# Recurrent tiles of a two-headed encoder layer: turns and router products of the last tile moved behind the state rows of this one

## The chip, the cores and the metric

One core of a Trainium2 chip runs the whole program. Times are device microseconds of one execution; the kernel before takes 1397.92 us (median of 3 runs, 1395.27 to 1398.96). The engines are named as the profile names them: PE is TensorE (matrix multiply), PEld its loads of weights, DVE is VectorE, ACT is ScalarE, POOL is GpSimd, SP issues DMAs.

## What is computed

One layer for 1024 prompt tokens and 64 sample tokens with a model width of 1024. A projection feeds two recurrences: RWKV-7 (8 heads of 64) and GLA (4 heads, key 64, value 128). Their normalised outputs go through one output projection and a gated residual; then the rows are normalised again and go to a router and 16 experts:

```
x = x + gt1 * (concat(y_rwkv, y_gla) @ w_out)
h = rmsnorm(x, norm2_g) * (1 + sc2) + sh2
lg = h @ w_router_group + b_router_group      # 4 groups, the best one is taken
le = h @ w_router_expert + b_router_expert    # 16 experts, the best 2 of the 4 in that group
out = sum over the 2 chosen experts of weight * swiglu(h)
```

The change touches the router's products (`lg`, `le`), the choice, and the order in which the RWKV output rows Y are summed.

## The kernel before

The program has three stages one after the other: the projection with its features (to about 447 us), the recurrences (447 to 886 us) and the experts. The change is in the second. It has nine tiles: n = 0 is the sample's 64 tokens, n = 1 to 8 are the prompt's, 128 tokens each. Every engine has a function `front(n, ...)` that writes out its own work for tile n by hand; nothing schedules it, each engine runs its list in order and waits on counting semaphores (`w(engine, name, count)`). Work on the *outputs* of a tile (norms, output projection, residual, router) is done one tile later, inside the `front` of the next one: `back(n0, n)` holds these steps and `behind("...")` puts them into PE's list. So "tile n" below means the front of n with the back of the tile ahead of it (n0 = n counts the tile whose output is worked on).

What PE does in one tile of the prompt, in order: turns of the features (`tb`, `tv`, `tgv`, `tk`, `tki`, L1653) between the two levels of a triangular inverse (`level`, `product`, L1678) and the means and variances of the last tile's output (`mu` L1687, `var` L1701, `gvar` L1695); four score products (L1661, `att` L1856) that alternate with the output projection of the last tile (`wo`, L1714). Then comes the part that is changed:

- G, 8 state products and 16 of MT with V (L1956, L1960), into bank 6; ACT copies it to `Gn`.
- `ht0`, `ht1` (L1731): 8 turns of `h2`, the normalised rows of the last tile, into banks 7 and 1; ACT copies them to `h2T`. They wait for `h2_made`, which DVE sets at the end of a chain: output projection, two gated adds (L2336, L2339), ACT's sum of squares and root (L2133 to L2113), two passes over 1024 columns (L2347, L2349).
- the GLA rows of heads 0 and 1 (L1967, L1969), SA = the inverse times Gn (L1984, bank 6, needs ACT's `G_read`), `rt` (L1741, the router's products, bank 7, copied by ACT as `parts`), the GLA rows of heads 2 and 3, `rt_fold` (L1748, sums the four parts, bank 7; DVE adds the bias, L2369, and chooses the experts, `select`, L2509 to L2531).
- the state update SU (L1997, L1998), then Y in bank 7: from the state (L2012), from V with RKT (L2017), from SA with RBT (L2017).
- the first inverse product of the next tile (`product`, banks 0 and 1).

In the code of before, PE's list reads there:

```
mm.then_inc(sg("G_done"), 1)
behind("ht0", "ht1")
...
gla_rows((0, 1))
...
mm.then_inc(sg("SA_done"), 1)
behind("rt")
gla_rows((2, 3)).then_inc(sg("O_done"), 1)
behind("rt_fold")
```

DVE takes the logits (`rt`, L2369) ahead of `spread` (the next tile's diagonal blocks, L2411 and L2414), then `select`, then the state's sum. After the last tile a short tail does the back of tile 8.

## Time and profile before

| what | value |
|---|---|
| runs | 1395.27, 1397.92, 1398.96 us |
| the profiled execution | 1394.45 us, of which the trace spans 1392.6 us |
| PE busy, share of the span | 1303.4 us, 94% |
| DVE, ACT, POOL busy | 532.1, 359.0, 294.6 us |
| mean granted clock of PE | 0.974 |

The profiled execution is 3.5 us below the median of the runs and just below the fastest of them. A busy share says how long an engine had an instruction in it, not what bounds the time; what bounds a stage is read from the idle time ahead of PE's instructions there, and from the engine that ended it. The granted clock is 1.00 where PE runs at 2.4 GHz and 0.50 at 1.2 GHz.

### The profile page before, as it was taken

To read this page: it belongs to the slowest core of one execution; us is meant where nothing else is said; L and a number is where in the kernel's file an instruction comes from. 1 tells how busy PE (TensorE), PEld (TensorE's weight loads), DVE (VectorE), ACT (ScalarE), POOL (GpSimd) and SP (SyncE) were. 2 spreads that over 40 slices of the span, in tenths; PEclk is the share of its full clock that TensorE was granted. 3 is DMA by queue.
4 is the path that set the end of the run, shared out by engine and by line. 5 is a ranking of instruction groups with operands and counts; after the bars stand their busy time and mean duration, and the time that the engine had idled before them with its cause. 6 is when DMAs were issued, how large, how long until landed. Compare 5 with 4: busy or idle time off the path is not lost. (4 is left out here: it accounts for less than half of the span.)

```text
span 1392.6 us, 25836 instructions
## 1 busy us (share of the span) xinstructions
PE 1303.4 (94%) x10655; PEld 993.3 (71%) x10655; DVE 532.1 (38%) x946; ACT 359.0 (26%) x701; POOL 294.6 (21%) x559
## 2 busy tenths in 40 slices
PE   6899999999999969999999998589999999999985
PEld 4677777777778846766676665588778878887842
DVE  4665555564352435544554453620000010000028
ACT  6341313131333323523353322111111011111113
POOL 4523232323341143123212300010000000000043
PEclk8999999999999999999999999789999999999988
DMA  9525362636231935443344301597799988898663
GB/s 355 161 93 191 125 223 93 223 113 231 69 108 59 292 91 126 112 128 79 90 111 128 83 2 54 214 387 289 263 378 376 396 335 313 300 349 325 224 250 155
DMA packets 194591, 274.88 MB, mean 197 GB/s; under 512 B 44240, under 2 KB 114958, under 8 KB 194472
## 3 DMA queue, kind: packets, MB, share of 16 engines
q1 hardware_dynamic: 170024, 222.02, 47.6%
q0 software_dynamic: 12464, 40.40, 7.5%
q10 hardware_dynamic: 11984, 10.76, 2.3%
q8 instruction: 88, 1.44, 0.4%
q14 instruction: 31, 0.25, 0.1%
HBM read 215.60 MB, written 57.54 MB: 196 GB/s over the span
## 5 line engine op out<-in xcount | busy, mean ns | idle before, releaser
L2888 PEld LDWEIGHTS banks<-moe_xT,moe_shared 128*128 128x128 f32 x2048 | 259.5, 191 | 8.9 <-issue 7.8
L2888 PE MATMUL banks<-moe_xT,moe_shared 128*128 128x128 f32 (+4 forms) x2048 | 262.2, 290 | 0.8 <-ACT moe_xT L3014 0.8
L825 PE MATMUL banks<-xT,w_pair 128*128 128x272 f32 x576 | 136.3, 393 | 1.9 <-ACT sig_w L972 1.9
L825 PEld LDWEIGHTS banks<-xT,w_pair 128*128 128x128 f32 x576 | 109.0, 190 | 26.4 <-issue 3.1
L1714 PE MATMUL banks<-mixer_w_out,mixer_yT 128*128 128x512 f32 x256 | 119.5, 611 | 3.8 <-DVE mixer_yT L2327 3.2
L2919 PE MATMUL banks<-moe_shared,moe_hid 128*128 128x512 f32 x256 | 112.5, 592 | 0.0
L3250 DVE TENSOR_TENSOR moe_hid<-moe_sil,banks 128x256 f32<-128x256 f32 (+4 forms) x16 | 7.4, 461 | 241.8 <-PE banks L2888 241.8
L825 PE MATMUL banks<-T,S 128*128 128x272 f32 x384 | 91.9, 392 | 0.0
L1714 PEld LDWEIGHTS banks<-mixer_w_out,mixer_yT 128*128 128x128 f32 x256 | 46.8, 192 | 55.4 <-issue 48.5
L2919 PEld LDWEIGHTS banks<-moe_shared,moe_hid 128*128 128x128 f32 x256 | 47.4, 190 | 53.6 <-issue 53.6
L825 PEld LDWEIGHTS banks<-T,S 128*128 128x128 f32 x384 | 73.0, 190 | 15.0
L2086 POOL TENSOR_TENSOR mixer_LTm<-mixer_LT,level 128x256 f32<-128x256 f32 (+1 forms) x36 | 26.4, 763 | 219.8 <-ACT mixer_LTo L2178 219.8
L2795 POOL DMA_INDIRECT moe_shared<-moe_input,moe_plan_token x19 | 18.3, 962 | 237.9 <-PE banks L2873 217.2
L3255 DVE TENSOR_TENSOR moe_hid<-moe_sil,banks 128x256 f32<-128x256 f32 (+4 forms) x16 | 7.4, 460 | 121.2 <-PE banks L2888 121.2
L825 PE MATMUL banks<-T,w_pair 128*128 128x272 f32 x192 | 46.0, 392 | 0.0
L825 PE MATMUL banks<-xT,S 128*128 128x272 f32 x192 | 46.0, 392 | 0.0
L3046 ACT COPY moe_yrow<-banks 128x512 f32<-128x512 f32 x32 | 18.8, 586 | 100.7 <-PE banks L2919 100.7
L180 PE MATMUL banks<-ident 128*128 128x128 f32 x308 | 41.4, 293 | 1.5 <-issue 1.5
L180 PEld LDWEIGHTS banks<-ident 128*128 128x128 f32 x308 | 39.1, 207 | 4.3 <-issue 3.7
L825 PEld LDWEIGHTS banks<-T,w_pair 128*128 128x128 f32 x192 | 36.5, 190 | 7.5
L825 PEld LDWEIGHTS banks<-xT,S 128*128 128x128 f32 x192 | 36.5, 190 | 7.5
L2999 PE MATMUL banks<-moe_shared,moe_scratch 128*128 128x512 f32 (+1 forms) x72 | 37.0, 673 | 3.8 <-DMA moe_shared<-expert_rows,slots 2.5
(509 smaller groups left out, 2016.3 us busy)
## 6 DMA issues: line engine op xcount, KB each, us to landing
moe_shared<-w_expert_gate SPq DMA_DIRECT2D x16, 2048.0 KB, 9.5
moe_shared<-w_expert_up SPq DMA_DIRECT2D x16, 2048.0 KB, 13.3
moe_shared<-w_expert_down SPq DMA_DIRECT2D x16, 2048.0 KB, 11.3
feats<-w_ada SPq DMA_DIRECT2D x8, 2048.0 KB, 7.6
w_pair<-w_in SPq DMA_DIRECT2D x24, 512.0 KB, 5.0
wada<-w_ada SPq DMA_DIRECT2D x4, 2048.0 KB, 23.5
expert_rows<-moe_xTo SPq DMA_DIRECT2D x16, 512.0 KB, 13.8
expert_rows<-moe_yrow ACTq DMA_DIRECT2D x15, 512.0 KB, 6.5
```

Of the source, the lines that this page charges most:

```text
L180: pe.matmul(bank[:, 0:P], ident[:, :], ident[:, :], start=True, stop=True)
L825: mm = pe.matmul(banks[:, 512 * (2 * g + h):512 * (2 * g + h) + CH], w[:, q, :], tokens[:, q, CH * h:CH * h + CH], start=begins and q == 0 ...
L1714: mm = pe.matmul(psum[4 - 2 * half][:, :], yT[:, q, :], w_out[:, q, 512 * half:512 * half + 512], start=begins and q == 4 * part, stop=end ...
L2086: nc.gpsimd.tensor_tensor(LTm[0:m, k - 4, g, :, :], LT[0:m, g, :, :], over4(c["level"][0:m, k - 4, :]), ALU.mult).then_inc(sg(f"LTm{g}_mad ...
L2795: pool.indirect_dma_start(out=xg[:, i % 2, :], out_offset=None, in_=d["h2"], in_offset=bass.IndirectOffsetOnAxis(ap=plan_token[:, col:col ...
L2888: mm = pe.matmul(bank[:, i * n:(i + 1) * n], wt[:, p % 2, q, (t0 + i) * P:(t0 + i + 1) * P], xT[:, p % 2, q, 0:n], start=q == 0, stop=q == ...
L2919: mm = pe.matmul(psum[5 + h][:, :], hid[:, q, 0:S_MAIN], wd[:, u, q, 512 * h:512 * h + 512], start=q == 0, stop=q == DE // P - 1)
L2999: mm = pe.matmul(pair(i)[0:m, 512 * h:512 * h + 512], diag[0:m, n, k, 0:m], y[n][0:m, 512 * h:512 * h + 512], start=k == 0, stop=k == 1)
L3046: nc.scalar.copy(yrow[:, u, 512 * h:512 * h + 512], psum[5 + h][:, :]).then_inc(sg("y_read"), 1)
L3250: V.tensor_tensor(hid[:, 0:2, 0:n], sil[:, 0:2, 0:n], halves(psum[1], p), ALU.mult).then_inc(sg("hid_made"), 1)
L3255: V.tensor_tensor(hid[:, 2:4, 0:n], sil[:, 2:4, 0:n], halves(psum[7], p), ALU.mult).then_inc(sg("hid_made"), 1)
```

## The change

The turns of `h2` go from behind G to behind SU, into bank 4 (first half) where they were in bank 7; `ht1` stays in bank 1. Y's first two sums (state, V) go ahead of SU, the third stays behind the turns. The router's products go behind the next tile's first inverse product, into columns 256 to 383 of bank 5; the fold goes into the next tile, behind `mu`, into columns 384 to 403 of bank 5. ACT copies the turns behind the squares of the GLA output and the parts at the end of the tile. DVE takes the logits behind the next tile's mean and chooses experts one tile later; the last two choices are in the tail. No operation is added or taken away.

```diff
-                        elif half == 0:
-                            w(pe, "ATT1_read", n + 1)
-                        else:
+                        elif half:
                             w(pe, "XX1_made", 3 * n + 3)
                         w(pe, "h2_made", n0)
-                        b_ = psum[(0 if tail else 7, 1)[half]]
+                        b_ = psum[(0 if tail else 4, 1)[half]]
...
                     w(pe, "ht1_read", n0)
+                    w(pe, "rt_read", n0 - 1)
...
-                            mm = pe.matmul(psum[7][32 * r:32 * r + 32, lanes(n0)], wr[:, 4 * q + r, :], h2T[:, 4 * q + r, lanes(n0)], start=q == 0, stop=q == 1)
+                            mm = pe.matmul(psum[5][32 * r:32 * r + 32, 256:256 + (DEC if n0 == 1 else P)], wr[:, 4 * q + r, :], h2T[:, 4 * q + r, lanes(n0)], start=q == 0, stop=q == 1)
...
-                    pe.matmul(psum[7][0:m, P:P + NG + NE], parts[:, 0:m], fold[:, :], start=True, stop=True).then_inc(sg("rt_done"), 1)
+                    pe.matmul(psum[5][0:m, 384:384 + NG + NE], parts[:, 0:m], fold[:, :], start=True, stop=True).then_inc(sg("rt_done"), 1)
...
+                        if k == 4 and g == 1:
+                            w(pe, "rt_read", n0 - 1)
...
                     behind("mu")
+                    if n > 1:
+                        back(n0 - 1, n)["rt_fold"]()
                     level(4)
...
                 mm.then_inc(sg("G_done"), 1)
-                behind("ht0", "ht1")
...
                 mm.then_inc(sg("SA_done"), 1)
-                behind("rt")
                 gla_rows((2, 3)).then_inc(sg("O_done"), 1)
-                behind("rt_fold")
...
+                for j in range(NJ):
+                    for v in (FIRST, SECOND):
+                        pe.matmul(psum[7][v, P * j:P * j + m], Ss[:, j, v], fR[:, j, 0:m], start=j == 0, stop=True, skip_group_check=j > 0)
...
+                rows_of_Y(tV, RKT)
...
                 if n == NP:
                     back(NT, n)["gvar"]()
...
+                behind("ht0", "ht1")
                 for g in range(2):
                     w(pe, f"RBT{g}_read", n1)
...
-                w(pe, "rt_read", n0)
...
+                rows_of_Y(SA, RBT).then_inc(sg("Y_done"), 1)
                 if m_next:
+                    product(n + 1, 4, 0, m_next)
                     w(pe, "ht1_read", n0)
-                    for g in range(2):
-                        product(n + 1, 4, g, m_next)
+                    product(n + 1, 4, 1, m_next)
+                behind("rt")
...
@@ ACT
                 take(psum[6][0:m, :], Gn[0:m, :], "G", None, -1.0)
-                if n == 1:
-                    ht_sample()
-                elif not first:
-                    ht(0)
-                    ht(1)
                 take(psum[6][0:m, :], SA[0:m, :], "SA", "Y_done")
-                first or rt()
...
                 if n == NP:
                     back(NT, P)[1]()
+                if n == 1:
+                    ht_sample()
+                elif not first:
+                    ht(0)
+                    ht(1)
                 w(act, "yr_made", n0)
                 take(psum[7][:, :].rearrange("p (a b) -> p a b", a=4)[:, :, 0:m], Ys[:, :, 0:m], "Y")
                 if m_next:
                     xk(n + 1, 4, m_next)
+                first or rt()
...
@@ DVE
                     mu()
+                    if n > 1:
+                        take_logits(n0 - 1)
                     update(4)
...
-                if not first:
-                    rt()
                 if m_next:
                     spread(n + 1, m_next)
-                if not first:
-                    select(n0)
+                if n > 1:
+                    select(n0 - 1)
                 w(dve, "SU_done", n1)
...
             yr()
+            take_logits(NP)
+            select(NP)
             add(0)
```

PE's list in a tile of the prompt, before, from the turns of `h2` (L1731) to the router's fold (L1748); ahead of it stand G's rows (L1956, L1960), behind it SU:

```order
L1731 MATMUL banks<-ident,mixer_h 128x128 x8
L1967 MATMUL banks<-feats,mixer_Gs 64x128 x2
L1969 MATMUL banks<-mixer_ATT,mixer_tGV 64x128 x2
L1967 MATMUL banks<-feats,mixer_Gs 64x128 x2
L1969 MATMUL banks<-mixer_ATT,mixer_tGV 64x128 x2
L1984 MATMUL banks<-mixer_Gn,mixer_TTx 64x64 x16
L1741 MATMUL banks<-mixer_h2T,mixer_wr 32x128 x8
L1967 MATMUL banks<-feats,mixer_Gs 64x128 x2
L1969 MATMUL banks<-mixer_ATT,mixer_tGV 64x128 x2
L1967 MATMUL banks<-feats,mixer_Gs 64x128 x2
L1969 MATMUL banks<-mixer_ATT,mixer_tGV 64x128 x2
L1748 MATMUL banks<-mixer_fold,mixer_parts 128x20
```

PE's list in the changed kernel from the same place, G's last rows (now L1962), up to SU:

```order
L1962 MATMUL banks<-mixer_tV,mixer_MT 64x64 x16
L1968 MATMUL banks<-feats,mixer_Gs 64x128 x2
L1970 MATMUL banks<-mixer_ATT,mixer_tGV 64x128 x2
L1968 MATMUL banks<-feats,mixer_Gs 64x128 x2
L1970 MATMUL banks<-mixer_ATT,mixer_tGV 64x128 x2
L1985 MATMUL banks<-mixer_Gn,mixer_TTx 64x64 x16
L1968 MATMUL banks<-feats,mixer_Gs 64x128 x2
L1970 MATMUL banks<-mixer_ATT,mixer_tGV 64x128 x2
L1968 MATMUL banks<-feats,mixer_Gs 64x128 x2
L1970 MATMUL banks<-mixer_ATT,mixer_tGV 64x128 x2
L1995 MATMUL banks<-feats,mixer_Ss 64x128 x8
L2001 MATMUL banks<-mixer_RKT,mixer_tV 64x128 x8
```

Between G and SA (L1985) only one set of GLA rows is left, and Y's state and V rows (L1995, L2001) stand ahead of SU. The list goes on, from the last product of SU into the next tile, whose first `level` product is the last row here:

```order
L2012 MATMUL banks<-mixer_tV,mixer_tK 64x64
L1729 MATMUL banks<-ident,mixer_h 128x128 x8
L2001 MATMUL banks<-mixer_RBT,mixer_SA 64x128 x8
L1678 MATMUL banks<-mixer_TX,mixer_LTm 64x64 x16
L1740 MATMUL banks<-mixer_h2T,mixer_wr 32x128 x8
L1653 MATMUL banks<-ident,mixer_feats 128x128 x4
L1687 MATMUL banks<-mixer_Ys,headones 128x512
L1747 MATMUL banks<-mixer_fold,mixer_parts 128x20
L1678 MATMUL banks<-mixer_XX,mixer_TX 64x64 x8
```

The turns (now L1729) stand behind SU, the router's products (L1740) behind the next tile's first inverse product, and the fold (L1747) behind the next tile's mean.

DVE's list in the changed kernel at the start of a tile, from the state's sum of the tile ahead to the first updates of the inverse:

```order
L2503 TENSOR_TENSOR mixer_S<-mixer_Ss,banks 64x256 x2
L2505 TENSOR_TENSOR mixer_S<-mixer_S,decay_end 128x256
L2315 SCALAR_TENSOR_TENSOR mixer_Ys<-banks,mixer_Ys 128x512
L2379 TENSOR_TENSOR logits<-banks,mixer_rbias 128x20
L2433 TENSOR_TENSOR mixer_TX<-mixer_TX,banks 128x8x16
L2437 TENSOR_TENSOR mixer_TX<-mixer_TX,banks 128x8x16
```

The logits (L2379) now stand between the mean and the updates of the inverse, for which PE waits later in the tile.

## Rows read from the trace of the kernel before

**Rows 1.** The page, part 1: busy time of each engine over the span.

```profile
PE 1303.4 (94%) x10655; PEld 993.3 (71%) x10655; DVE 532.1 (38%) x946; ACT 359.0 (26%) x701; POOL 294.6 (21%) x559
```

**Rows 2.** The waits, 470 to 860 us: total us, times, longest us.

```profile
PE banks L1731 <- DVE mixer_h L2349: 8.8, 7, 1.3
```

**Rows 3.** The timeline of PE, tile 5: start us, us, instructions [idle before <- releaser].

```profile
703.55 1.06 PE L1731 MATMUL banks<-ident,mixer_h 128*128 128x128 f32 x8 [1.25 <-DVE mixer_h L2349]
704.55 0.44 PE L1967 MATMUL banks<-mixer_feats,mixer_Gs 128*64 128x128 f32 x4
...
705.47 1.10 PE L1984 MATMUL banks<-mixer_Gn,mixer_TTx 128*64 128x64 f32 x32
706.50 0.65 PE L1741 MATMUL banks<-mixer_h2T,mixer_wr 128*32 128x128 f32 x16
707.08 0.44 PE L1967 MATMUL banks<-mixer_feats,mixer_Gs 128*64 128x128 f32 x4
...
708.10 0.40 PE L1748 MATMUL banks<-mixer_fold,mixer_parts 128*128 128x20 f32 x2
708.43 0.34 PE L1997 MATMUL banks<-mixer_SA,mixer_tB 128*64 128x64 f32 x4
...
709.41 1.09 PE L2012 MATMUL banks<-mixer_feats,mixer_Ss 128*64 128x128 f32 x16
...
711.16 1.09 PE L2017 MATMUL banks<-mixer_RBT,mixer_SA 128*64 128x128 f32 x16
712.18 1.15 PE L1678 MATMUL banks<-mixer_TX,mixer_LTm 64*64 64x64 f32 x32
...
713.75 1.02 PE L1687 MATMUL banks<-mixer_Ys,headones 128*128 128x512 f32 x2
714.71 0.68 PE L1678 MATMUL banks<-mixer_XX,mixer_TX 64*64 64x64 f32 x16
```

**Rows 4.** The timeline of ACT, the same tile.

```profile
702.41 0.60 ACT L2194 ACTIVATE mixer_Gn<-banks 128x512 f32<-128x512 f32 x1 [0.91 <-PE banks L1960]
704.22 1.07 ACT L2139 COPY mixer_h2T<-banks 128x512 f32<-128x512 f32 x2 [1.21 <-PE banks L1731]
...
707.22 0.27 ACT L2144 COPY mixer_parts<-banks 128x128 f32<-128x128 f32 x1
...
712.35 0.60 ACT L2194 ACTIVATE mixer_Ys<-banks 128x512 f32<-128x512 f32 x1 [2.79 <-PE banks L2017]
```

**Rows 5.** The timeline of DVE, the same tile.

```profile
702.18 1.22 DVE L2349 TENSOR_TENSOR mixer_h<-mixer_h,mixer_rows 128x1024 f32<-128x1024 f32 x1
...
708.54 0.18 DVE L2369 TENSOR_TENSOR logits<-banks,mixer_rbias 128x20 f32<-128x20 f32 x1 [3.89 <-PE banks L1748]
...
710.01 0.13 DVE L2509 TENSOR_TENSOR mixer_ahead<-logits 128x16 f32<-128x16 f32 x1
...
712.33 0.18 DVE L2531 TENSOR_TENSOR before<-before,either 128x16 f32<-128x16 f32 x1
...
714.82 0.69 DVE L2309 SCALAR_TENSOR_TENSOR mixer_Ys<-banks,mixer_Ys 128x512 f32<-128x512 f32 x1 [0.95 <-PE banks L1687]
```

**Rows 6.** The timeline of PE, tile 1: the turns of the sample's rows.

```profile
518.42 0.63 PE L1774 MATMUL banks<-ident,mixer_h 128*128 128x128 f32 x4 [0.26 <-DVE mixer_h L2364]
```

**Rows 7.** The timeline of PE, the tail behind tile 8.

```profile
850.30 3.67 PE L1714 MATMUL banks<-mixer_w_out,mixer_yT 128*128 128x512 f32 x8 [0.61 <-DVE mixer_yT L2317]
...
862.74 8.62 PE L1714 MATMUL banks<-mixer_w_out,mixer_yT 128*128 128x512 f32 x16 [3.18 <-DVE mixer_yT L2327]
```

**Rows 8.** The timeline of DVE, the tail: the first gated add.

```profile
867.96 0.69 DVE L2336 TENSOR_TENSOR mixer_x<-banks,mixer_rows 128x512 f32<-128x512 f32 x1 [5.28 <-PE banks L1714]
```

**Rows 9.** The timeline of PE, tile 4: a stall without a releaser.

```profile
626.09 0.45 PE L1678 MATMUL banks<-mixer_TX,mixer_LTm 64*64 64x64 f32 x7 [1.87 <-issue]
```

**Rows 10.** Busy time by stretch around it: engines, then PEclk, DMA share, GB/s.

```profile
617.00:624.00 7.00, 7.00 (x149) 5.77 (x145) 5.24 (x17) 3.34 (x8) 0.00 (x0) 1.00 0.78 208
624.00:631.00 7.00, 5.13 (x55) 3.57 (x52) 1.65 (x3) 2.31 (x6) 0.00 (x0) 0.76 0.23 59
```

More of the change, by code:

```diff
@@ L1985, in front, with rows_of_Y @@
                 mm.then_inc(sg("SA_done"), 1)
-                behind("rt")
                 gla_rows((2, 3)).then_inc(sg("O_done"), 1)
-                behind("rt_fold")
                 if n == 0:
                     keep_running(pe, psum[4], ident, 4)
+                w(pe, "RKT0_read", n1)
+                w(pe, "RKT1_read", n1)
+                w(pe, "ATT1_read", n1)
+                for j in range(NJ):
+                    for v in (FIRST, SECOND):
+                        pe.matmul(psum[7][v, P * j:P * j + m], Ss[:, j, v], fR[:, j, 0:m], start=j == 0, stop=True, skip_group_check=j > 0)
+                def rows_of_Y(left, right):
+                    for h in range(8):
+                        j, q = head(h)
+                        g, i = h % 2, h // 2
+                        mm = pe.matmul(psum[7][q, P * j:P * j + m], left[0:m, 64 * h:64 * h + 64], right[0:m, g, i * P:i * P + m], start=False, stop=True, skip_group_check=True)
+                    return mm
+                rows_of_Y(tV, RKT)
                 w(pe, "TB_read", n1)
@@ L2001, in front @@
                     back(NT, n)["gvar"]()
+                if n == 0:
+                    keep_running(pe, psum[4], ident, 4)
+                behind("ht0", "ht1")
                 for g in range(2):
                     w(pe, f"RBT{g}_read", n1)
[L2004 to L2018 removed]
+                rows_of_Y(SA, RBT).then_inc(sg("Y_done"), 1)
                 if m_next:
+                    product(n + 1, 4, 0, m_next)
                     w(pe, "ht1_read", n0)
[L2021 to L2022 removed]
+                    product(n + 1, 4, 1, m_next)
+                behind("rt")
             def turn_state(i):
@@ L2042, in _ @@
             bk = back(NT, NP)
-            for name in ("wo0b", "mu", "wo1b", "var"):
+            bk["wo0b"]()
+            back(NP, NP)["rt_fold"]()
+            for name in ("mu", "wo1b", "var"):
                 bk[name]()
@@ L2138, in ht @@
                     w(act, f"ht{half}_done", n0)
-                    nc.scalar.copy(h2T[:, 4 * half:4 * half + 4, 0:m], psum[(0 if n0 == NT else 7, 1)[half]][:, :].rearrange("p (a b) -> p a b", a=4)[:, :, 0:m]).then_inc(sg(f"ht{half}_read"), 1)
+                    nc.scalar.copy(h2T[:, 4 * half:4 * half + 4, 0:m], psum[(0 if n0 == NT else 4, 1)[half]][:, :].rearrange("p (a b) -> p a b", a=4)[:, :, 0:m]).then_inc(sg(f"ht{half}_read"), 1)
                 def rt():
@@ L2143, in rt @@
                     w(act, "rt_done", n0 - 1)
-                    nc.scalar.copy(parts[:, lanes(n0)], psum[7][:, lanes(n0)]).then_inc(sg("rt_parts_read"), 1)
+                    nc.scalar.copy(parts[:, lanes(n0)], psum[5][:, 256:256 + (DEC if n0 == 1 else P)]).then_inc(sg("rt_parts_read"), 1)
                 def norm_sample():
@@ L2364, in norm_sample, with take_logits @@
                     nc.vector.tensor_tensor(h2[:, 0:512], h2[:, 0:512], rows_s[:, SHIFT, :], ALU.add).then_inc(sg("h2_made"), 1)
-                def rt():
-                    w(dve, "rt_done", n0)
-                    dve.wait_ge(sg("router_loaded"), 64)
-                    nc.vector.tensor_tensor(c["logits"][0:m, tile_of(n - 1), :], psum[7][0:m, P:P + NG + NE], rbias[0:m, :], ALU.add).then_inc(sg("rt_read"), 1)
-                return mu, yg, yr, add, norm, rt, add_sample, norm_sample
+                return mu, yg, yr, add, norm, add_sample, norm_sample
+            def take_logits(n0):
+                m = DEC if n0 == 1 else P
+                w(dve, "rt_done", n0)
+                dve.wait_ge(sg("router_loaded"), 64)
+                nc.vector.tensor_tensor(c["logits"][0:m, tile_of(n0 - 1), :], psum[5][0:m, 384:384 + NG + NE], rbias[0:m, :], ALU.add).then_inc(sg("rt_read"), 1)
             def front(n, u, m, n0, n1, n2, m_next):
                 first = n == 0
-                mu, yg, yr, add, norm, rt, add_sample, norm_sample = back(n, u, DEC if n == 1 else P, n0)
+                mu, yg, yr, add, norm, add_sample, norm_sample = back(n, u, DEC if n == 1 else P, n0)
                 at = bass.ds(tile_of(n), 1)
@@ L2537, in _ @@
             steps(dve, front)
-            mu, yg, yr, add, norm, rt = back(NT, 1, P, NT)[0:6]
+            mu, yg, yr, add, norm = back(NT, 1, P, NT)[0:5]
             yg()
@@ L2545, in _ @@
             norm()
-            rt()
+            take_logits(NT)
             select(NT)
```

19 lines of the change are left out of this document (2 added, 17 removed).

## The prediction

> **What bounds the kernel now.** The page first: PE has an instruction in it for 94% of the span [rows 1]. That alone does not say that PE is the bound, so the second view is the list of waits over the nine recurrent tiles. Among the waits of PE one repeats: seven times the turns of `h2` wait for DVE's second pass over the normalised rows, 8.8 us in all, 1.3 us at the longest [rows 2]. The third view is PE's timeline of one tile. Tile 5 shows it: 1.25 us idle ahead of the turns at 703.55, and behind it every group begins as the last one ends, to the next tile's mean at 713.75 [rows 3]. So in these tiles PE's list is the chain, and the only thing that interrupts it regularly is this wait. The list is in order, so whatever stands behind the turns waits too, though it does not need `h2`.
>
> **What the change removes.** DVE is done with `h2` at 702.18 + 1.22 = 703.40 [rows 5]; PE was free at 703.55 - 1.25 = 702.30 [rows 3]. In the new list these come ahead of the turns, start to start in the same rows: GLA rows 0.92 (704.55 to 705.47), SA 1.03 (to 706.50), GLA rows 1.02 (707.08 to 708.10), Y from the state and from V 1.75 (709.41 to 711.16), SU 0.98 (708.43 to 709.41), together 5.70. The turns are then due at 702.30 + 5.70 = 708.00, 4.6 us behind `h2`. The wait goes in full, and there is no reason for it to come back smaller: 8.8 us over tiles 2 to 8. In tile 1 the sample's turns wait 0.26 us in the same way [rows 6]; they move too, and 0.26 goes.
>
> **What it moves, at what cost.** No instruction is added, so PE's own work is the same sum in another order. After the turns (1.00, to 709.00) come Y's third sum (1.02), the inverse products and `tB` (1.57, 712.18 to 713.75), the router's products (0.58, 706.50 to 707.08), the mean at 712.17 (0.96), the fold (0.33, 708.10 to 708.43), and the first level product at 713.46, where it was at 714.71 [rows 3]: 1.25 earlier. That holds if nothing in the new order waits. Each place where a cover got thinner, with the rows that price it:
>
> - SA needs ACT's copy of G. Before, the turns and the GLA rows lay between; now only the GLA rows, so SA is due at 702.30 + 0.92 = 703.22. The copy ends at 702.41 + 0.60 = 703.01 [rows 4], and PE started its turns 0.15 behind DVE's end (703.40 to 703.55), so SA can start at 703.16. Cover left: 0.06 us, the thinnest of all. I take nothing; the upper bound is 0.2 us a tile, should a copy come a little later.
> - The second inverse product and the router's products need ACT's copies of the turns. They ended 1.74 us behind the turns' start (703.55 to 704.22 + 1.07) [rows 3, 4], so now at 709.74; the second product is due half of 1.08 behind 710.02, at 710.56. Cover 0.8 us: nothing.
> - The mean needs ACT's copy of Y, which now stands behind the copies of the turns. Y is complete at about 710.1; ACT's copy started 0.1 behind it and takes 0.60 [rows 4], so it ends near 710.8, and the mean is due at 712.17. Cover 1.3 us: nothing.
> - The fold needs ACT's `parts` (0.27 [rows 4]): the products end at 711.7, the copy near 712.1, the fold is due at 713.13. Nothing.
> - The second half of the next tile's first level now waits until DVE has read the logits out of bank 5. DVE starts its mean 1.07 behind PE's (713.75 to 714.82) and takes 0.69, the logits 0.18 [rows 3, 5]: 712.17 + 1.07 + 0.69 + 0.18 = 714.11, and some 0.15 for PE to start. PE is due there one half level behind 713.46; a group of sixteen level products takes an estimated 0.5 (0.68 less what overlaps [rows 3]), a half level two of them, so 714.46. Cover 0.2 us. I take nothing; the upper bound is 0.2 us a tile. Behind the logits on DVE wait the updates of the inverse; they start at 714.1 and not at 713.9, which is about when their first product is done, so PE, which comes for them only behind two more groups of turns, does not see it.
> - `select` takes 712.33 + 0.18 - 710.01 = 2.50 us of DVE [rows 5]. Before, it ran between the blocks of the next tile and the state's sum. Now its logits are a tile old and DVE need not wait 3.89 us for the fold [rows 5], so all of this is done earlier. Nothing. SP's list is not touched: it stores `h2` when DVE is done with it, as before, and loads the next features when Y is done, which is no later than before.
> - The two other ends of the path. In the tail, before, the output projection waited 0.61 us for DVE's GLA output [rows 7]; PE now comes there later in its list, behind the router's products that wait for ACT's copies, while the fold (0.33) goes behind it. So between nothing and 0.61 us is saved; I take 0.3. DVE's last two choices now stand between `yr` and the first gated add. The output projection began at 862.74, that is when `yr` was made, and its first half reached DVE at 867.96 [rows 7, 8]: 5.2 us, against 0.2 + 2.5 for the logits and the choice. Hidden.
>
> **The sum.** 8.8 + 0.26 + 0.3 = 9.4 us less, nothing added. For the profiled execution (span 1392.6, its own time 1394.45) that is 1394.45 - 9.4 = 1385.1; it lay 3.5 us below the median and a little below the fastest of the three runs, so I put the sum against the median: 1397.92 - 9.4 = **1388.5 us**, or 0.67% faster. A measurement of this kernel can tell about 0.3%, 4.2 us, from no change.
>
> **The rivals.**
>
> *The covers are too thin (chance 0.12).* SA's 0.06 us and the level's 0.2 us come from one tile; a slightly later ACT copy turns the removed wait into two small ones. By the bounds: 8 tiles by 0.2 and 7 by 0.2 are 3.0 us, 1391.5 us. For it: the thin numbers. Against: ACT sat idle 0.91 us ahead of its copy of G [rows 4], so nothing delays it.
>
> *A stall of another kind recurs more often (0.08).* In tile 4 PE stood still for 1.87 us in the middle of a group of products, with no releaser [rows 9], and behind it the mean granted clock was 0.76 over 7 us, between the two levels of 1.2 and 2.4 GHz; just before, the DMA engines were 0.78 busy with the next tile's features [rows 10]. The price is 1.87 + 0.24 x 7 = 3.6 us. It looks like the supply of instructions standing behind those transfers, which the profile does not prove. It is not the change's target, but the list behind Y is longer and shifted against the transfers: one more such stall gives 1392.1, two give 1395.7; without the one of now it would be 1384.9.
>
> The Trainium skill (Runtime: NRT & Kernel Launch, "Instruction fetch mechanics") states that an engine's instructions come in blocks of 16 KiB over a DMA queue of its own and that crossing a block is mostly hidden. By that rule no such stall would be met at all, and this rival's chance would be nothing; the 1.87 us row speaks against it, and I leave the 0.08.
>
> *Slower (0.03).* The same mechanism in every tile: the 1.25 us of idle PE may be what lets the supply of instructions catch up ahead of the dense groups of small products between G and the second level. Without it the stall would come in each of seven tiles: 7 x 3.6 - 9.4 = 15.8 us more, 1413.7. From three more stalls on (10.8 against 9.4) the change loses. Against it: in PE's timeline of tiles 2 to 8 there is one such stall, and its tile had had its idle 1.25 us too, at no profit.
>
> *It does nothing (0.05).* The wait only changes its name, because something that I read as early is not: 1397.9. Against it: `h2` is 4.6 us early in the new order, and behind the recurrences everything that I see starts from their end, so nothing there gives the time back.
>
> **How the numbers follow.** The forecast has the remaining 0.72. It spreads by its own noise from 1384.9 (the stall of tile 4 gone) to the 1391.5 of thin covers. With one more stall at 1392.1 the range of 1384.5 to 1393.0 leaves out the two-stall case, no gain, and slower. Faster by over 0.3% means below 1393.7: forecast 0.72, thin covers 0.12, one stall 0.04, so 0.88. Within 0.3%: two stalls 0.04 and nothing 0.05, so 0.09. Slower: 0.03.
>
> **What would show it.** Right: no idle row ahead of the turns; the turns of two neighbouring tiles 1.25 us closer to each other than before; no new row for SA behind ACT or for the level behind DVE's logits above 0.2 us; DVE's wait for the fold gone; the recurrences some 9 us shorter, the experts as long as before. Wrong step by step: a wait ahead of SA says that the cover by GLA rows fails; one ahead of the second half of the first level says that the logits come too late; one ahead of the mean or the second product says that ACT's new order is late. A gap with no releaser and a granted clock below 1.00 behind it would be the stall. A span that is shorter in the recurrences and longer behind them would make the whole prediction wrong.

## The result, and the profile after

The changed kernel takes 1381.68 us (median of 4 runs, 1377.14 to 1382.86), the kernel before 1398.36 us beside it (4 runs, 1395.27 to 1398.96): ratio 0.9884 [0.9858, 0.991], 1.2% faster. That is in the direction of the prediction and 2.8 us below the lower end of its range. The profiled execution took 1382.86 us with a span of 1381.0.

The page, part 1, of the changed kernel:

```profile
PE 1300.9 (94%) x10655; PEld 993.5 (72%) x10655; DVE 531.4 (38%) x946; ACT 359.2 (26%) x701; POOL 293.9 (21%) x559
```

Same instructions, same share, 2.5 us less of PE's busy time [rows 1]: as little a statement on the bound as before. The list of PE's waits over the nine tiles, 470 to 860 us (total us, times, longest us):

```profile
PE banks L1661 <- DMA feats<-feature_major: 8.5, 1, 8.5
PE banks L1714 <- DVE mixer_yT L2333: 3.2, 1, 3.2
...
PE banks L1678 <- issue: 1.2, 1, 1.2
...
PE banks L1740 <- ACT mixer_h2T L2145: 0.6, 1, 0.6
```

The wait of the turns for DVE [rows 2] is gone, seven times out of seven. What is new is 0.6 us once, in the tail, and 0.3 us once without a releaser; the 3.2 us are in both kernels and stand just behind 860 us in the one before [rows 7]. The timeline of PE in tile 5 of the changed kernel (start us, us, instructions, idle ahead and its releaser):

```profile
693.86 1.10 PE L1962 MATMUL banks<-mixer_tV,mixer_MT 128*64 128x64 f32 x32
694.79 0.39 PE L1968 MATMUL banks<-mixer_feats,mixer_Gs 128*64 128x128 f32 x4
...
695.44 0.39 PE L1970 MATMUL banks<-mixer_ATT,mixer_tGV 128*64 128x128 f32 x4
695.72 1.15 PE L1985 MATMUL banks<-mixer_Gn,mixer_TTx 128*64 128x64 f32 x32
...
700.40 1.09 PE L1729 MATMUL banks<-ident,mixer_h 128*128 128x128 f32 x8
701.42 1.09 PE L2001 MATMUL banks<-mixer_RBT,mixer_SA 128*64 128x128 f32 x16
...
704.59 1.02 PE L1687 MATMUL banks<-mixer_Ys,headones 128*128 128x512 f32 x2
705.45 0.29 PE L1747 MATMUL banks<-mixer_fold,mixer_parts 128*128 128x20 f32 x2
705.68 0.68 PE L1678 MATMUL banks<-mixer_XX,mixer_TX 64*64 64x64 f32 x16
```

No row has an idle time in brackets, nor has any of the rows left out. DVE and ACT in the same tile, the rows that answer to [rows 4, 5]:

```profile
694.84 1.23 DVE L2355 TENSOR_TENSOR mixer_h<-mixer_h,mixer_rows 128x1024 f32<-128x1024 f32 x1
...
705.65 0.69 DVE L2315 SCALAR_TENSOR_TENSOR mixer_Ys<-banks,mixer_Ys 128x512 f32<-128x512 f32 x1 [3.23 <-PE banks L1687]
706.26 0.17 DVE L2379 TENSOR_TENSOR logits<-banks,mixer_rbias 128x20 f32<-128x20 f32 x1
```

```profile
695.06 0.60 ACT L2200 ACTIVATE mixer_Gn<-banks 128x512 f32<-128x512 f32 x1 [0.91 <-PE banks L1962]
...
701.09 1.07 ACT L2145 COPY mixer_h2T<-banks 128x512 f32<-128x512 f32 x2 [1.96 <-PE banks L1729]
702.62 0.60 ACT L2200 ACTIVATE mixer_Ys<-banks 128x512 f32<-128x512 f32 x1 [0.46 <-PE banks L2001]
```

DVE finishes `h2` at 696.07 and the turns come for it at 700.40, 4.3 us later. The logits wait for nothing on DVE, where they waited 3.89 us [rows 5].

To see where the time went, take the start of one row that occurs once in each tile (`tGV,tKI`, L1876) and the distances between neighbours; the last interval goes from tile 8 to the first product of the experts (`before,ones`), "to experts" from there to the first product of an expert's weights (`moe_xT,moe_shared`). All in us, worked out from PE's timelines, one profiled execution each; the names of the other kernels are explained with the experiments:

| kernel | 0-1 | 1-2 | 2-3 | 3-4 | 4-5 | 5-6 | 6-7 | 7-8 | tail | to experts |
|---|---|---|---|---|---|---|---|---|---|---|
| before | 48.38 | 45.72 | 45.38 | 49.16 | 45.38 | 45.38 | 45.42 | 45.38 | 51.87 | 36.67 |
| before, again | 48.23 | 46.93 | 45.38 | 47.52 | 45.37 | 45.42 | 45.41 | 45.38 | 52.04 | 39.14 |
| changed | 48.66 | 44.73 | 44.35 | 45.14 | 43.70 | 43.70 | 43.70 | 43.70 | 50.11 | 40.35 |
| changed, again | 49.18 | 44.99 | 43.89 | 45.15 | 44.07 | 43.70 | 43.70 | 43.70 | 50.11 | 39.24 |
| no wait, old order | 51.62 | 45.65 | 45.38 | 46.31 | 44.09 | 44.60 | 44.10 | 44.23 | 49.10 | 39.19 |
| fold only | 48.73 | 45.71 | 45.15 | 46.79 | 45.04 | 45.08 | 45.04 | 45.03 | 51.91 | 37.57 |
| fold behind Y | 48.56 | 45.42 | 45.57 | 47.15 | 45.32 | 45.33 | 45.33 | 45.33 | 50.21 | 37.52 |
| Y in one piece | 49.35 | 45.79 | 44.18 | 45.18 | 44.17 | 43.97 | 43.98 | 44.02 | 48.34 | 36.81 |
| shifted stream | 51.41 | 44.64 | 43.79 | 44.73 | 45.97 | 43.70 | 43.70 | 43.70 | 50.12 | 37.09 |
| changed, more cover | 48.54 | 44.87 | 43.70 | 45.14 | 43.70 | 43.70 | 43.70 | 43.70 | 48.42 | 34.74 |
| before, more cover | 48.73 | 44.98 | 45.38 | 47.51 | 45.38 | 45.38 | 45.42 | 45.38 | 50.39 | 33.25 |
| changed, more cover, again | 49.50 | 44.81 | 43.89 | 45.33 | 43.70 | 43.72 | 43.70 | 43.70 | 50.11 | 33.42 |

From before to changed the sum of the nine intervals falls by 14.3 us, where the prediction had 9.4. An undisturbed tile went from 45.38 to 43.70, that is 1.68 us and not 1.25. The interval 3-4, which holds tile 4's stall, gave 4.0. Behind the recurrences the first product of an expert's weights came 3.7 us later in this execution; this is taken up below.

### The profile page after: what moved, and what is told of

Its sections match the earlier page's. It is cut to its first block and busy times, and to the rows that moved or that the text cites. A ratio compares the mean times of both kernels' runs of the same rounds, so it can differ in the third digit from the quotient of the medians.

```text
span 1381.0 us, 25828 instructions
## 1 busy us (share of the span) xinstructions
PE 1300.9 (94%) x10655; PEld 993.5 (72%) x10655; DVE 531.4 (38%) x946; ACT 359.2 (26%) x701; POOL 293.9 (21%) x559
## 3 DMA queue, kind: packets, MB, share of 16 engines
q8 instruction: 88, 1.44, 0.4%
```

## The experiments

**The two kernels once more, beside each other.** No edit.

> The kernel before, unchanged, for a second profile. Theory 1 (the profiled execution of before was a lucky one): its recurrences again take about 440 us from tile 0 to the experts' first product, with tiles 45.38 us apart, but the stretch from the end of the recurrences to the first gate product, 36.7 us in the first profile, is nearer 40 us, and the time is 1397 to 1399 us. Theory 2 (the first profile is typical): 36.7 us again, time about 1394.5 us. The stall of 3.8 us in tile 4 either comes back at the same product (then it is tied to the program) or does not (then it is chance).

> The changed kernel, unchanged, with more rounds. Both theories: tiles 43.70 us apart where no stall falls, time 1377 to 1383 us, ratio to before 0.987 to 0.990. Theory 1 (luck at the start of the experts, on both sides): the stretch behind the recurrences differs from the 40.4 us of the first profile, between 36.7 and 40.4, and the time moves with it. Theory 2 (the change itself costs 3.7 us there): 40.4 us again.

Before: 1395.76 us (8 runs); changed: 1381.46 us (6 runs), ratio 0.9899 [0.986, 0.9937] against the 23 runs of the kernel before beside it, whose median is 1396.51. The table shows 45.38 and 43.70 again. "To experts" went from 36.67 to 39.14 us in the kernel before and from 40.35 to 39.24 in the changed one, so the 3.7 us between the first two profiles belong to those executions and not to the change. Each kernel's longest stall came back ahead of the same product of the same tile, with its own length: 1.87 us before, 1.18 us changed. This is the row of the first changed execution:

```profile
622.08 0.38 PE L1678 MATMUL banks<-mixer_TX,mixer_LTm 64*64 64x64 f32 x5 [1.18 <-issue]
```

**The wait alone, in the old order.** `h2` gets a second buffer, and the turns of tiles 3 to 8 read the rows of the tile ahead, which are long done; nothing is moved.

```diff
+        H2 = [h2, h2b]
...
-                        w(pe, "h2_made", n0)
+                        early = n0 > 2 and not tail
+                        rows_ = H2[(n0 - early) % 2]
+                        w(pe, "h2_made", n0 - early)
```

> The order of before, but from tile 3 on PE turns the normalised rows of one tile earlier, which lie in a second buffer, so that no turn waits for DVE; the router then sees rows that belong to the tile ahead, so the experts' stage is not comparable and only the recurrent tiles are read. Forecast (the wait costs its idle row, 1.25 us): tiles 45.38 - 1.25 = 44.13 us apart. Rival (the wait also lays bare the end of the last product ahead of it): 45.38 - 1.41 = 43.97 us. If the new order as such gains nothing, 43.70 us as in the changed kernel.

The router here sees rows of the tile ahead, so the output is not the layer's, and its time, 1526.78 us, says nothing, as the experts get other tokens. PE's timeline of the old order without the wait:

```profile
700.99 1.10 PE L1963 MATMUL banks<-mixer_tV,mixer_MT 128*64 128x64 f32 x32
702.02 1.09 PE L1734 MATMUL banks<-ident,mixer_h 128*128 128x128 f32 x8
703.04 0.44 PE L1970 MATMUL banks<-mixer_feats,mixer_Gs 128*64 128x128 f32 x4
```

Two tiles take 44.09 and 44.10: 1.28 us less than 45.38, near the 44.13 that was expected. Of the two others from tile 5 on, 44.60 holds a stall of 0.28 us, and the 44.23 is not explained. So the wait was worth what it showed, and the remaining 0.40 of the 1.68 comes from the new order itself. Note G's last rows: 1.03 us from their start to that of the turns, but 0.93 to the GLA rows in the changed kernel (693.86 to 694.79). The same 32 products cost 0.10 more when a group of another form follows.

**The fold alone.** Only the fold, the logits and the choice move; turns, router's products and Y stay.

```diff
                     behind("mu")
+                    if n > 1:
+                        back(n0 - 1, n)["rt_fold"]()
                     level(4)
...
                 gla_rows((2, 3)).then_inc(sg("O_done"), 1)
-                behind("rt_fold")
```

> Only the router's fold, the logits and the choice are moved into the next tile (and the parts into bank 5); turns, router's products and Y stay where they were before. Forecast (the fold costs the same wherever it stands): tiles 45.38 us apart, time as before, ratio 1.000. Rival (a fold between the GLA rows and the state update costs more than one behind the mean): tiles about 0.2 us shorter, 45.18 us, 7 x 0.2 = 1.4 us of the time, ratio 0.999; the idle 1.25 us ahead of the turns stays.

1393.34 us (10 runs), ratio 0.998 [0.9957, 1.0004]: too little for a whole-run comparison to tell from nothing. The tiles tell it: 45.04 against 45.38. The timeline of PE:

```profile
706.17 0.39 PE L1974 MATMUL banks<-mixer_ATT,mixer_tGV 128*64 128x128 f32 x4
706.39 0.34 PE L2001 MATMUL banks<-mixer_SA,mixer_tB 128*64 128x64 f32 x4
...
707.32 1.10 PE L2015 MATMUL banks<-mixer_feats,mixer_Ss 128*64 128x128 f32 x16
...
711.66 1.02 PE L1687 MATMUL banks<-mixer_Ys,headones 128*128 128x512 f32 x2
712.52 0.29 PE L1749 MATMUL banks<-mixer_fold,mixer_parts 128*128 128x20 f32 x2
712.75 0.68 PE L1678 MATMUL banks<-mixer_XX,mixer_TX 64*64 64x64 f32 x16
```

Start to start, the fold takes 0.23 and not 0.33 [rows 3], the mean ahead of it 0.86 and not 0.96, the last GLA rows 0.22 and not 0.32, SU 0.93 and not 0.98: 0.35 in four places, and no wait is involved in any of them. What differs is the neighbour. Each row prints a pair of numbers ahead of its shape, here called the form: `128*64` for GLA rows and SU, `128*128` for mean and fold. Two theories were open: the fold is dear because of its place (each passage of PE from a group of one form to a group of another costs), or because of something of its own.

**The fold at another place between groups of unlike form.** As above, but the fold stands behind Y's third sum (128\*64) and ahead of the inverse product (64\*64).

```diff
-                    if n > 1:
-                        back(n0 - 1, n)["rt_fold"]()
                     level(4)
...
+                if n < NP:
+                    behind("rt_fold")
                 if m_next:
                     product(n + 1, 4, 0, m_next)
```

> As the run with the fold alone moved, but the fold stands behind Y's third sum, ahead of the next tile's first inverse product, so between groups with 64-wide outputs on both sides, as it stood before between the GLA rows and the state update. Theory A (a group with 128-wide outputs costs about 0.1 us where it follows one with 64-wide outputs, and another 0.1 us where a narrow one follows it; behind the mean, which is wide itself, the fold pays neither a second time): tiles 45.2 us apart, the fold 0.33 us to the next start, the mean 0.96 us again. Theory B (any later place is as good, since the fold only has to be away from the products of which ACT makes its parts): 45.04 us, as behind the mean.

The timeline of PE, with DVE's read of the logits among it:

```profile
710.75 0.40 PE L1749 MATMUL banks<-mixer_fold,mixer_parts 128*128 128x20 f32 x2
711.08 1.15 PE L1678 MATMUL banks<-mixer_TX,mixer_LTm 64*64 64x64 f32 x32
...
712.65 1.02 PE L1687 MATMUL banks<-mixer_Ys,headones 128*128 128x512 f32 x2
713.60 0.68 PE L1678 MATMUL banks<-mixer_XX,mixer_TX 64*64 64x64 f32 x16
...
714.32 0.17 DVE L2382 TENSOR_TENSOR logits<-banks,mixer_rbias 128x20 f32<-128x20 f32 x1
...
714.63 0.68 PE L1678 MATMUL banks<-mixer_XX,mixer_TX 64*64 64x64 f32 x16
```

The fold takes 0.33 again, the mean 0.95 again, and a tile 45.33, where theory A had 45.2 (one run, 1393.72 us beside 1397.39). The price follows the place. A tile is longer than theory A had it by what lies in the first level behind the mean: 713.60 to the next group at 715.71 is 2.11, against 2.01 with the fold behind the mean. There the logits are in the way: the second half of that level may not start before DVE has read them, and here it starts 0.15 us behind their end in each of six tiles, as PE started 0.15 behind DVE's end ahead of the turns [rows 3, 5], and 1.03 instead of 0.98 behind the first half. With the fold behind the mean that distance is 0.23. The other 0.05 lies in the second half itself and stays open.

**One idle product at two places.** A direct test on the changed kernel: one idle 128\*128 product per tile, once between GLA rows and Y's state rows (both 128\*64), once between `tB` and the mean (both 128\*128).

```diff
                 w(pe, "ATT1_read", n1)
+                if n > 0:
+                    keep_running(pe, psum[7], ident, 1)
                 for j in range(NJ):
```

> The changed kernel with one idle 128x128 product per tile put between the GLA rows of heads 2 and 3 and Y's state rows, both groups of 128*64 products. Idle products of this kind take 0.244 us elsewhere (112 passes in 13.7 us). Theory (what the fold costs among 64-wide groups is two passages of PE from one tile form to another and back, 0.12 to 0.17 us each by the two kernels that moved the fold alone): the distance from tile to tile in the undisturbed tiles rises from 43.70 to 43.70 + 0.24 + 0.24 to 0.34, that is 44.18 to 44.28. Rival (the passages cost nothing, the fold was dear for another reason, its semaphore or its 20 columns): 43.95.

```diff
                     w(pe, "Y_read", n0)
+                    keep_running(pe, psum[7], ident, 1)
                     pe.matmul(by_four(psum[7], n0), headones[:, :], Ys[:, :, lanes(n0)], start=True, stop=True).then_inc(sg("mu_done"), 1)
```

> The changed kernel with the same one idle 128x128 product per tile put between the turns tB and the mean, both of the form 128*128. Both theories: 43.70 + 0.24 = 43.95, no passage is added. If it is as dear as the one among the 64-wide groups, the theory of the passages falls.

The timeline of PE with the idle product among the 64-wide groups, and then with it among the 128-wide ones:

```profile
744.46 0.39 PE L1970 MATMUL banks<-mixer_ATT,mixer_tGV 128*64 128x128 f32 x4
744.78 0.49 PE L180 MATMUL banks<-ident 128*128 128x128 f32 x2
745.20 1.09 PE L1997 MATMUL banks<-feats,mixer_Ss 128*64 128x128 f32 x16
746.12 1.04 PE L2003 MATMUL banks<-mixer_RKT,mixer_tV 128*64 128x128 f32 x16
```

```profile
748.71 0.66 PE L1653 MATMUL banks<-ident,mixer_feats 128*128 128x128 f32 x4
749.20 0.39 PE L180 MATMUL banks<-ident 128*128 128x128 f32 x2
749.43 1.02 PE L1688 MATMUL banks<-mixer_Ys,headones 128*128 128x512 f32 x2
```

One run of each (1386.05 and 1384.69 us). A tile takes 44.27 us with the first (four tiles of 44.27 to 44.30, one more of 44.43) and 43.92 to 43.96 with the second (five tiles). The same product costs 0.57 among groups of another form and 0.22 among its own; the difference, 0.35 us, is two passages, 0.17 each. The theory of passages holds for these two forms and its rival, 43.95 for both, falls.

**Y in one piece.** On the changed kernel, Y's state and V rows go back behind SU and the turns.

```diff
-                rows_of_Y(tV, RKT)
                 w(pe, "TB_read", n1)
...
                     w(pe, f"RBT{g}_read", n1)
+                rows_of_Y(tV, RKT)
                 rows_of_Y(SA, RBT).then_inc(sg("Y_done"), 1)
```

> The changed kernel with Y in one piece: its state and V rows go back behind the turns, ahead of its third sum. The turns are then due 1.75 us earlier, still 2.8 us behind the end of DVE's pass, and the state update 1.75 us earlier, at about ACT's copy of SA. Forecast (only the place of the turns and the fold counts, Y's split is no gain by itself): tiles 43.7 to 43.9 us apart, ratio to before 0.990 as for the changed kernel. Rival (the split is needed to cover ACT's copy of SA): a wait of 0.2 us or more ahead of the state update in every tile, 43.9 us and more.

1387.52 us (4 runs), ratio 0.9934 [0.9909, 0.9959] against the kernel before, where 0.990 was forecast. A tile takes 43.97 to 44.18, in the undisturbed ones 0.27 more than changed: the forecast missed and its rival holds. The timeline of PE shows where:

```profile
698.36 0.39 PE L1970 MATMUL banks<-mixer_ATT,mixer_tGV 128*64 128x128 f32 x4
698.83 0.34 PE L1996 MATMUL banks<-mixer_SA,mixer_tB 128*64 128x64 f32 x4
```

The last GLA rows take 0.47 to the start of SU instead of 0.22. SU needs ACT's copy of SA, which ends at 698.58, just when SU is due (698.36 + 0.22); the profile names no releaser for so short a wait, but SU starts 0.25 behind the copy's end in five tiles running. Y's first two sums are what covered it. So splitting Y is what makes room: without it the new order has a thin cover that does fail.

**A shifted stream of instructions.** On the changed kernel, 32 idle products in the wait for the features of tile 1 shift everything behind them by 128 instructions of PE (64 products and 64 loads of weights).

```diff
+                    if n == 1:
+                        for g in range(2):
+                            w(pe, f"XX{g}_made", 3 * n + 2)
+                        keep_running(pe, psum[0], ident, 32)
                     if m_next:
                         diagonal_scores(n + 1, m_next)
```

> The changed kernel with 32 idle matmuls (64 loads and 64 products) in tile 1, where PE waits 8 us for features anyway; they shift everything behind them by 128 instructions in PE's stream. Theory 1 (the stall without a releaser comes from the supply of instructions, at fixed places of the stream): the stall of 1.18 us five products ahead of the end of tile 4's second inverse product moves to another place, changes its length or goes. Theory 2 (it belongs to that operation and its tile, or to the transfer of features): it stays at the same product with the same length. Besides, PE runs the first score products behind the wait at 2.4 GHz instead of 1.2, some 2 us; tiles stay 43.70 us apart, the time 1377 to 1381 us.

```profile
485.94 7.31 PE L180 MATMUL banks<-ident 128*128 128x128 f32 x64
496.92 2.08 PE L1661 MATMUL banks<-feats 64*128 64x128 f32 x16 [3.67 <-DMA feats<-feature_major]
...
612.58 0.27 PE L2016 MATMUL banks<-mixer_tV,mixer_tK 128*64 128x64 f32 x2 [0.82 <-issue]
...
667.53 0.68 PE L1678 MATMUL banks<-mixer_TX,mixer_LTm 64*64 64x64 f32 x16 [2.05 <-issue]
```

1384.71 us (4 runs), ratio 0.9907 [0.9883, 0.9931], above the 1377 to 1381 that was expected; the two stalls, 2.87 us together against 1.18, are 1.7 us of that. They are now at other products, one of them a tile later. The kernel with the idle product among the 64-wide groups says the same on a small scale: its three idle products ahead of tile 4 add six products (two passes each), and its stall of 1.59 us stands six products earlier in the same group, with 11 products left where the changed kernel has 5. The hoped-for gain at tile 1 was missed: although PE idled only 3.67 us ahead of the features, its first products took 2.08 us, as they do behind 8.48 us in the changed kernel.

**More cover at the experts' start.** 14 more idle products ahead of the experts' plan and 16 ahead of the first gathered rows, in the changed kernel, then, side by side, in the kernel before and in the changed one.

```diff
-            keep_running(pe, psum[5], ident, 42)
+            keep_running(pe, psum[5], ident, 56)
...
+            keep_running(pe, psum[5], ident, 16)
             turn_tile(0, 0)
```

> The changed kernel with more idle-time matmuls at the start of the experts: 56 instead of 42 behind the ranks, and 16 new ones ahead of the first turns of gathered rows. Theory 1 (the 36.7 to 40.4 us from the end of the recurrences to the first gate product differ by the clock alone, which falls to 1.2 GHz behind the idle 2.3 to 3.5 us there): that stretch takes 36 to 37 us in every profile, its granted clock stays near 1.00 behind the first microseconds, and the median falls by 2 to 4 us below the changed kernel's, to 1377.5 to 1379.5. Theory 2 (the stretch is bound by DVE and by the gathers, and the clock hides behind them): 39 to 40 us, no gain.

> The kernel before with the same added idle-time matmuls at the start of the experts as in the run of the changed kernel with more cover. Theory 1 (the clock behind the recurrences is chance on both sides, and the change gains in the recurrences alone): the stretch from the end of the recurrences to the first gate product falls to 35 to 36 us here too, the median by about 2 us to 1394 to 1396 us, and the difference to the changed kernel with the same cover is that of the recurrences, 13 to 14 us. Theory 2 (the change gained or lost something at the start of the experts): 36.7 us or more stays here, or the difference is outside 12 to 15 us.

> The changed kernel with more cover once more, on the chip of the run above, as its partner: 34.7 us from the end of the recurrences to the first gate product again, tiles 43.70 us apart, median 1378 to 1381 us, ratio to before 0.985 to 0.990.

Changed: 1379.63 us (4 runs, ratio 0.9876 [0.9851, 0.99]) and again 1378.31 (4 runs, 0.9853 [0.9826, 0.9881]); before: 1389.84 (6 runs, 0.9936 [0.991, 0.9963]). The kernel before gains by the cover, clear of noise. The changed kernel has its lowest medians with it, but these intervals overlap the 0.9884 [0.9858, 0.991] and 0.9899 [0.986, 0.9937] without it, so a gain there is not shown by the times. PE's timeline of the changed kernel without and with the cover (the second of the two runs), the plan's products and the rows behind them:

```profile
888.16 7.87 PE L2877 MATMUL banks<-moe_scratch,moe_xT 128*128 128x35 f32 x36 [3.27 <-DVE moe_xT L3207]
895.96 5.99 PE L2869 MATMUL banks<-moe_shared,cT 128*32 128x128 f32 x128
```

```profile
887.51 4.18 PE L2877 MATMUL banks<-moe_scratch,moe_xT 128*128 128x35 f32 x36 [0.42 <-DVE moe_xT L3208]
891.62 3.70 PE L2869 MATMUL banks<-moe_shared,cT 128*32 128x128 f32 x128
```

The same 36 products take 7.87 us behind 3.27 us of idle time and 4.18 behind 0.42. With the cover, "to experts" is 33.25 us in the kernel before and 33.42 in the changed one beside it (34.74 in the first changed run with cover, where 36 to 37 was expected): no cost of the change shows there. The medians of the two differ by 11.5 us, less than the 12 to 15 that was expected. Their nine intervals differ by 10.1, and by 11.8 when the last output projection, 7.13 us in the one execution and 8.83 in the other, is counted alike.

## Why the prediction missed, step by step

**The wait goes in full: right.** Forecast 1.25 us a tile; the wait alone is worth 1.28 (old order, no wait), and none is left in any tile. `h2` is early by 4.3 us where 4.6 was forecast.

**The covers: all but SA's hold.** The prediction took nothing for SA and worked out a cover of 0.06. SA is in fact late: it starts 0.28 behind the start of the last GLA rows (695.44 to 695.72), where such rows take 0.22, and 0.05 behind the end of ACT's copy of G at 695.66. So PE stands some 0.06 us a tile, within the bound of 0.2. The copy was on time, 1.80 us behind the start of G's last rows in both kernels; PE came for it 1.80 behind that start and not 2.01, since G's last rows and the GLA rows take 0.93 and 0.87 up to the next start, where the prediction had 1.09 and 0.92. Nothing shows at the second product, the mean or the fold. Behind the logits the cover is 0.08 and not 0.2: the second half of the level starts 0.23 behind their end, and 0.15 is what PE needs. The rival of thin covers is right about the mechanism and not about this kernel: with Y in one piece it costs 0.27 us a tile at SU, and with the fold behind Y 0.05 to 0.10 at the level.

**"PE's own work is the same sum in another order": this step failed.** The prediction put the cost of the moved work at nothing; the runs show that it falls by about 0.40 us a tile. The rows gave it away. Read [rows 3] for the forms alone, from G to the first level: 128\*64, turns 128\*128, GLA and SA 128\*64, router 128\*32, GLA 128\*64, fold 128\*128, SU and Y 128\*64, inverse 64\*64, `tB` and mean 128\*128, level 64\*64, nine passages from one form to another. In the changed order GLA, SA, GLA, Y and SU follow each other, and mean and fold stand with `tB`: six. Three passages at the 0.17 of the idle product, taken alike for all pairs of forms, are an estimated 0.5 us a tile; 0.40 was measured beside the wait's 1.28, and SA's 0.06 is part of what is missing. The fold alone removes two and gave 0.34; the fold behind Y removes one and gave 0.05, or 0.15 without the level's 0.10, which is no passage. The fold, which the prediction moved at its old price of 0.33, costs 0.23 beside the mean. Over the six intervals from tile 2 on and the tail, 0.4 each, that is an estimated 2.8 us.

The Trainium skill (TensorEngine Tiling (Array Packing), "Key Properties") states that a change of the tiling mode, not of the tile alone, drains TensorE. The rows agree that such a change costs time: 0.17 us each in the two kernels with the idle product. The prediction did not weigh that rule; with three changes fewer in each tile it speaks for a larger gain than the one forecast.

**The tail: a little mis-sized.** Forecast 1.25 for the wait in tile 8 and 0.3 behind it. The changed tail:

```profile
835.08 0.65 PE L1740 MATMUL banks<-mixer_h2T,mixer_wr 128*32 128x128 f32 x16 [0.55 <-ACT mixer_h2T L2145]
...
848.34 8.83 PE L1714 MATMUL banks<-mixer_w_out,mixer_yT 128*128 128x512 f32 x16 [3.18 <-DVE mixer_yT L2333]
```

The wait for the GLA output [rows 7] is gone and the one for ACT's copies stands in its place, as the prediction said; of the 0.61 only 0.06 is saved, where it took 0.3. All the same the tail is 1.76 us shorter, and 1.97 if the last output projection (8.62 before, 8.83 here) is counted alike. DVE's two choices are hidden behind that projection, as forecast.

**The stall: the right rival, on the other side.** The prediction priced the stall of tile 4 at 3.6 us and allowed for one more or none. Each kernel has one of over 1.1 us in tile 4, and shorter ones beside it: the reading that tiles 2 to 8 held one alone was wrong, as the first profile of before has 0.46 us in tile 2 and the second 1.04. Tile 4's excess over its neighbours fell from 3.78, 2.14 and 2.13 us (three executions of the list of before) to 1.44, 1.45, 1.44 and 1.63 (four of the changed list). The 3.78 is the one in which the granted clock was 0.76 behind the stall [rows 10]; in the second execution it was 1.00 over the same stretch, 624 to 631 us, around a stall of the same 1.87. So some 0.7 us of the gain repeats, and 1.6 of the 2.3 in the first pair is that execution's clock.

That this stall belongs to a place in PE's stream is shown: the place repeats from run to run and moves when the stream is shifted. Counted in PE's products and loads of weights from the start of the program, the stalls of 0.15 us and more without a releaser in the recurrences of all fourteen traces stand at 6177, 7159, 7401, 8141, 9361, 9601, 10831, 11563 and 13777, or up to ten behind one of these. The distance from one place to the next is a whole multiple of some 240 to 247. At which of these places PE stalls, and for how long, differs from kernel to kernel. (One wait ahead of SU, with Y in one piece, carries no releaser either and is not counted.) The Trainium skill (Runtime: NRT & Kernel Launch, "Instruction fetch mechanics") has instructions fetched in blocks, with the cost of crossing one mostly hidden. Stalls at such even distances agree with the blocks, and 1.18 to 2.05 us at one of them is not hidden here. A place alone does not make a stall: the kernel with the idle product among the 128-wide groups has none in tile 4 (43.95 us). That the transfers of features make a crossing slow was only argued and not tried. The rival "slower", by which the stall would come in every tile without the idle 1.25 us, did not come about: tiles 6 to 8 of the changed kernel have none.

**The sum.** In the recurrences 14.3 us against 9.4: 2.2 from the cheaper groups in the five intervals that show them cleanly (3-4 to 7-8), 2.3 from tile 4's smaller excess, 0.2 from the tail, 0.2 from the first three intervals, which gained 1.7 where the sum had 1.5. From profiled to profiled execution only 11.6 us of this arrives, since "to experts" was 3.7 us longer and what follows it 1.1 shorter; from median to median 16.7 does (15.1 when both were run again). Without the clock behind the stall and with the last output projection counted alike, the recurrences give 12.9 us in the first pair of executions, 13.2 in the second and 11.8 with the cover: about 12 to 13. The 2 to 4 us more between the medians without the cover are not in any trace, because the other executions have none. Where they lie stays open; the experts' start, where "to experts" varies from 36.7 to 40.4 us without the cover, is the likely place, not a shown one.

**The range.** It reached down to 1384.5 for the stall alone. That moved groups might cost less beside other neighbours had no place in it, nor had the difference between one profiled execution and the others. The failed step alone would not have left the range: 1388.5 less the estimated 2.8 is 1385.7. What carried the time to 1381.68 is that step, tile 4's smaller excess (0.7 us that repeat) and the part between the medians that stays open.

## What to carry to other kernels

When groups of matmuls are moved, list the form of each group in the old and in the new order and count the changes of form: here each cost about 0.17 us (measured between `128*64` and `128*128`), and a reordering that gathers like forms gains even where there was no wait. Price a moved instruction by a row in which it has its new neighbours, not its old ones. Compare kernels by the distance between the same row of neighbouring tiles: it told 0.05 us from 0.34, where the medians of ten runs could not tell 3 us from nothing.

## What the runs showed of the hardware that was not expected

The last output projection of the tail takes 7.13 us in five of the fourteen profiled executions and 8.60 to 8.83 in the nine others, behind the same 3.18 us of idle time. Busy time by stretch around it (engines, then the granted clock, DMA share, GB/s), in the changed kernel and in the changed one with more cover at the experts, whose list is the same up to there:

```profile
848.00:858.00 10.00, 8.83 (x16) 3.55 (x16) 4.67 (x19) 0.00 (x0) 0.00 (x0) 0.83 0.09 25
```

```profile
849.00:857.00 8.00, 7.13 (x16) 2.96 (x16) 4.37 (x18) 0.00 (x0) 0.00 (x0) 1.00 0.09 22
```

In the one the granted clock was 0.83 on the mean, between the levels of 1.2 and 2.4 GHz, in the other 1.00. What PE does ahead of it is the same in both, so one trace of a kernel does not say which of the two it will be: 1.7 us that belong to no edit. At the experts' start the same happens on a larger scale. The stretch from the first idle products to the first gathered rows, in the kernel before and in the same kernel with more cover:

```profile
888.00:923.00 35.00, 28.75 (x330) 27.34 (x329) 19.90 (x63) 1.85 (x5) 5.79 (x10) 0.78 1.03 375
```

```profile
885.00:917.00 32.00, 29.62 (x391) 28.43 (x389) 20.32 (x65) 2.02 (x5) 6.21 (x10) 0.96 1.03 372
```

With the gaps shortened by 30 idle products the granted clock is 0.96 where it was 0.78, and the kernel before went from 1398.33 to 1389.84 us. Of these 8.5 us the traces show 3.4 to 5.9 here ("to experts", 36.67 and 39.14 without the cover, 33.25 with it).
